# Convolution's up projections with x's two parts as one 512-column operand, and VectorE reading the taps from a sum in SBUF

## The chip, the cores and the metric

The kernel runs on one NeuronCore of a Trainium2 chip, in one launch. The metric is the device time of that core in microseconds, and lower is better. A profiled execution comes with a trace of every engine: TensorE (PE, its weight loads apart as PEld), VectorE (DVE), ScalarE (ACT), GpSimd (POOL) and the queue of SyncE (SP), which issues the loads of weights.

## What is computed

Two transformer-like blocks run on 256 rows of 1024 float32 values. The change touches one part of the first block, the convolutional feed-forward. With f the normalised rows (256 x 1024):

```python
def conv_ffn(h, w_up, conv_w, conv_b, w_down):
    u = h @ w_up                                   # 1024 -> 2 * 2816
    up = jnp.pad(u, ((0, 0), (CONV_WIDTH - 1, 0), (0, 0)))
    u = sum(up[:, i:i + T] * conv_w[i] for i in range(CONV_WIDTH)) + conv_b
    gate, val = jnp.split(u, 2, axis=-1)
    return (jax.nn.gelu(gate, approximate=True) * val) @ w_down
```

Before it in the first block lie two mixers and an output projection; after it the second block has two gated feed-forwards of the same width (ffn1 and ffn2) with a mixer between them, and a last gated projection. A product is taken in three parts to keep float32 accuracy: a weight w and an activation x are each split in a high and a low part, and w_hi x_hi + w_hi x_lo + w_lo x_hi is summed.

## The kernel before

**Weights.** All weights come as a stream of units of 1 MB (128 x 2048 float32). A ring of four slots holds them in `w_raw`, `w_hi` and `w_lo`. SP loads unit u when unit u-4 has been used by PE (`load`, L414). ScalarE copies it to `w_hi` (`split`, L1394), which also waits for that use; VectorE takes `w_raw - w_hi` into `w_lo` (`split`, L1832). PE starts a unit when its `w_lo` is there (`lo_split`). ScalarE and VectorE each work in one hand-written order: in step j of a stage they split unit j+2 first and then do the step's own work (`in_step`).

**Up projections.** `conv_up` has 22 units: 11 pairs, the even unit with 256 columns of the gate side, the odd unit with the same 256 columns of the value side. The first two units have a special order (`first_pair`), their result lies with rows on the partitions in banks 4 and 5, is copied by ScalarE to `gsig` (L1651) and turned by eight PE transposes (L1116) into banks 0 and 1. Each later unit goes through `unit_t`: for 2 column groups and 8 k-tiles three products of 256 columns (`mm3_t`, L597), 48 in all, into one bank, j % 4. Two tiles of 128 columns share a bank.

**The work behind a unit.** When PE has finished unit j, ScalarE writes the current row's tap and the bias of each of the two tiles from the bank (L1666) to `cgate` or `cval`. VectorE waits for both (L2292) and adds the taps one row back (L2295) and two rows back (L2301), reading the bank: four instructions. These then free the bank. After an odd unit ScalarE takes the gelu of the pair's gate (L1671), VectorE multiplies (`hid`, L2309), and GpSimd makes the high and low parts of the hidden tile (L538, L541). So in step j VectorE's order is: low split of unit j+2, four taps of unit j, and in an odd step the wait for gelu and `hid`. ScalarE's is: high split of unit j+2, two first taps of unit j, and in an odd step gelu, once VectorE's taps are done.

**The neighbours.** `conv_down` follows with 11 units through `unit_r` (L637) and a special order for the last two (L689), in banks 4 to 7. `ffn1` and `ffn2` do their up projections with `unit_b` (L624): x's high and low parts lie side by side in `x_both`, so w_hi is multiplied with both as one operand of 512 columns, and w_lo with the high part in 256 columns, into the same bank; 32 products per unit, two banks per unit, and VectorE adds a bank's two halves (L2335).

Of the kernel before, what the change touches and what calls it, by code (L numbers as in the profile page):

```python
# [25 lines left out]
ALU = mybir.AluOpType  # L26
# [139 lines left out]
def two_layers(nc, io, out):  # L166
# [21 lines left out]
    with ctx:  # L188
# [127 lines left out]
        row_fin = sb("row_fin", [P, D], F32, ff)  # L316
        ff.close()
# [275 lines left out]
        def _(pe):  # L593
# [509 lines left out]

            def up_pairs(name, taken_gate, taken_val, n):

                def body(j, it):
                    if it is None and j < 2:
                        return
                    pe.wait_ge(S(taken_val if j % 2 else taken_gate), at(j // 2 + 1, it, 2))
                    if it is None and j == 2:  # L1110
                        unit_t(FIRST[name] + j, it, 8, x_hi, x_lo, (j % 4,), 0)
                        pe.wait_ge(S("rows_out"), AGAIN["rows_out"][1] + 2)
                        for i in range(2):
                            for c in range(2):
                                for m in range(NHALF):
                                    tr = pe.transpose(pb[i][:, c * T + m * P:c * T + (m + 1) * P],  # L1116
                                                      gsig[:, m, i * T + c * P:i * T + (c + 1) * P], ident)
                        tr.then_inc(S("rows_turned"), 1)
                        for part in range(1, 4):
                            unit_t(FIRST[name] + j, it, 8, x_hi, x_lo, (j % 4,), part)  # L1120
# [5 lines left out]
            UP_BANKS = ((4, 5), (6, 7), (0, 1), (2, 3))  # L1126
# [34 lines left out]
            out_rows("conv_down", KF, h_hi, h_lo, ready=hidden_ready("conv"))  # L1161
# [225 lines left out]
        def _(act):  # L1387
# [90 lines left out]
            def out_squares(n, m):  # L1478
# [3 lines left out]
                for c in range(2):  # L1482
                    out_part(act, n, m, c)
                    done = merged[:, 4 * m + 2 * c:4 * m + 2 * c + 2, :] if n == 1 else (cgate, cval)[m][:, c, :, :]
                    act.activation(done.rearrange("p i n -> p (i n)"), pb[4 + 2 * m + c][:, :], ACT.Square,
# [160 lines left out]
            def conv_first_tap(j, it):  # L1646
# [174 lines left out]
        def _(dve):  # L1821
# [428 lines left out]
            def out_normed(n, row, row_sem, landed):  # L2250

                def out(m):
                    dve.wait_ge(S(row_sem), landed)
                    for c in range(2):
# [6 lines left out]
                        ins = dve.tensor_tensor(xn[:, m, cc], pb[4 + 2 * m + c][:, :], row[:, cc], ALU.mult)  # L2261
# [382 lines left out]
```

## Time and profile before

| | |
|---|---|
| median of 3 runs | 1089.06 us (1088.99 to 1089.53) |
| profiled execution | 1088.86 us, of which the trace spans 1087.1 us |
| mean granted TensorE clock | 0.994 |
| PE busy | 1065.9 us, 98% of the span |
| VectorE busy | 735.0 us, 68% |
| ScalarE busy | 513.9 us, 47% |
| GpSimd busy | 197.9 us, 18% |
| conv_up on PE | about 303 to 430.9 us |
| conv_down on PE | 430.9 to about 492 us |

A row of the trace has an instruction's start, its duration, engine, line and operands; in the timeline several instructions of one kind can stand in one row, with the time from the first's start to the last's end. An instruction of VectorE or ScalarE can begin a little before the one ahead of it on its engine is recorded as ended, so the distance between starts is what one adds to its engine's queue. Matmuls are pipelined and their ends are modelled.

### The profile page before, as it was taken

How to read it: one execution, taken by the hardware profiler on the slowest of the kernel's cores; microseconds unless marked ns; L12 is line 12 of the kernel's file. 1: busy time of each engine (PE TensorE's matmuls, PEld its weight loads, DVE VectorE, ACT ScalarE, POOL GpSimd, SP SyncE). 2: the span in 40 equal slices, each digit the busy share in tenths (PEclk: the TensorE clock that was granted, in tenths of full speed). 3: DMA queues.
4: the chain of work that ended last, by engine and by line, in shares of the span. 5: the costliest groups of instructions: out<-in, count | busy, mean ns of one | idle time of the engine just before them, and what ended most of it. 6: DMA issues, size and time to landing. Idle time of an engine off the chain costs nothing.

```text
span 1087.1 us, 19267 instructions
## 1 busy us (share of the span) xinstructions
PE 1065.9 (98%) x8012; PEld 943.6 (87%) x8012; DVE 735.0 (68%) x907; ACT 513.9 (47%) x602; POOL 197.9 (18%) x153
## 2 busy tenths in 40 slices
PE   7999999999999999999999999999999999999996
PEld 7978788999899999888888888889878898888885
DVE  6859555578678787547767644699856577675465
ACT  5373342554566555346434334644754544343353
POOL 2001262000002321000332400150400123322000
PEclk9989999999999999999999999999999999999998
DMA  8533323446465555555555555754433565555551
GB/s 282 192 117 117 118 80 118 120 165 230 156 207 170 184 193 183 193 166 193 182 179 184 189 194 180 257 162 156 159 117 102 178 223 187 183 186 191 194 193 39
DMA packets 125445, 185.36 MB, mean 171 GB/s; under 512 B 3200, under 2 KB 96944, under 8 KB 125376
## 3 DMA queue, kind: packets, MB, share of 16 engines
q1 hardware_dynamic: 123264, 177.60, 49.9%
q0 software_dynamic: 1968, 6.65, 1.9%
q8 instruction: 52, 0.85, 0.3%
q14 instruction: 17, 0.14, 0.0%
q10 hardware_dynamic: 144, 0.13, 0.0%
HBM read 183.31 MB, written 1.05 MB: 170 GB/s over the span
## 4 chain that ended last, share of the span: by engine, by line
PE 85%; DVE 7%; ACT 3%; DMA 2%; issue 2%; POOL 0%; SPq 0%; POOLq 0%; DVEq 0%; ACTq 0%
PE bank L637 26%; PE bank L624 21%; PE bank L597 20%; PE bank L689 4%; PE bank L767 3%; DVE w_lo L1832 2%; PE bank L912 2%; DVE xbc_f L2454 1%; PE bank L1362 1%; ACT w_hi L1394 1%; DMA w_raw<-in_w_out 1%; DMA w_raw<-in_ffn_w_up 1%; PE bank L716 1%; PE bank L1296 1%; PE bank L829 1%
## 5 line engine op out<-in xcount | busy, mean ns | idle before, releaser
L1832 DVE TENSOR_TENSOR w_lo<-w_raw,w_hi 128x2048 fp32r<-128x2048 f32 x167 | 392.8, 2361 | 187.5 <-ACT w_hi L1394 186.9
L1394 ACT ACTIVATE w_hi<-w_raw 128x2048 fp32r<-128x2048 f32 x166 | 316.4, 1916 | 149.4 <-DMA w_raw<-in_ffn_w_down 87.4
L597 PE MATMUL bank<-x_both,w_hi 128*128 128x256 f32 x1280 | 231.4, 283 | 0.2
L624 PE MATMUL bank<-x_both,w_hi 128*128 128x512 f32 x640 | 218.5, 394 | 0.0
L597 PEld LDWEIGHTS bank<-x_both,w_hi 128*128 128x128 f32 x1280 | 196.9, 189 | 1.8 <-issue 0.5
L597 PE MATMUL bank<-x_both,w_lo 128*128 128x256 f32 x640 | 180.3, 282 | 0.0
L624 PE MATMUL bank<-x_both,w_lo 128*128 128x256 f32 x640 | 166.1, 280 | 0.0
L624 PEld LDWEIGHTS bank<-x_both,w_hi 128*128 128x128 f32 x640 | 114.8, 188 | 20.5
L637 PE MATMUL bank<-w_hi,x_both 128*128 128x512 f32 x384 | 130.0, 406 | 0.1
L624 PEld LDWEIGHTS bank<-x_both,w_lo 128*128 128x128 f32 x640 | 120.5, 188 | 6.9
L597 PEld LDWEIGHTS bank<-x_both,w_lo 128*128 128x128 f32 x640 | 121.0, 189 | 0.0
L538 POOL CAST h_hi<-hid 128x512 f32 (+1 forms) x33 | 58.6, 1775 | 267.6 <-DVE hid L2341 135.1
L637 PEld LDWEIGHTS bank<-w_hi,x_both 128*128 128x128 f32 x384 | 73.2, 191 | 17.9 <-DVE w_lo L1832 0.5
L637 PE MATMUL bank<-w_hi,h_hi 128*128 128x512 f32 x216 | 84.9, 393 | 0.0
L637 PE MATMUL bank<-w_hi,h_lo 128*128 128x512 f32 x216 | 84.5, 391 | 0.0
L637 PE MATMUL bank<-w_lo,h_hi 128*128 128x512 f32 x216 | 83.8, 388 | 0.0
L637 PE MATMUL bank<-w_lo,x_both 128*128 128x512 f32 x192 | 76.4, 398 | 0.0
L481 POOL TENSOR_TENSOR norm_s<-norm_s 128x1 f32<-128x1 f32 x18 | 10.1, 560 | 282.1 <-DVE norm_s L1861 159.1
L1691 ACT ACTIVATE gate<-gate 128x512 f32<-128x512 f32 x20 | 12.6, 632 | 102.6 <-DVE gate L2335 102.6
L541 POOL TENSOR_TENSOR h_lo<-hid,h_hi 128x512 f32 (+1 forms) x33 | 51.3, 1553 | 4.7 <-POOL h_hi L538 3.9
L637 PEld LDWEIGHTS bank<-w_hi,h_lo 128*128 128x128 f32 x216 | 40.4, 187 | 9.5
L637 PEld LDWEIGHTS bank<-w_lo,h_hi 128*128 128x128 f32 x216 | 40.5, 188 | 8.9
(455 smaller groups left out, 1532.1 us busy)
## 6 DMA issues: line engine op xcount, KB each, us to landing
w_raw<-in_w_in SPq DMA_DIRECT2D x45, 1024.0 KB, 5.0
w_raw<-in_ffn_w_up SPq DMA_DIRECT2D x44, 1024.0 KB, 5.0
w_raw<-in_ffn_w_down SPq DMA_DIRECT2D x33, 1024.0 KB, 4.9
w_raw<-in_ffn_w_gate SPq DMA_DIRECT2D x22, 1024.0 KB, 5.1
w_raw<-in_w_out SPq DMA_DIRECT2D x12, 1024.0 KB, 4.9
w_raw<-in_w_branch_ret SPq DMA_DIRECT2D x4, 1024.0 KB, 5.1
w_raw<-in_ple_w_gate SPq DMA_DIRECT2D x4, 1024.0 KB, 5.0
w_raw<-in_w_branch_rw SPq DMA_DIRECT2D x2, 1024.0 KB, 5.8
```

The lines of the kernel that those rows point to most:

```text
L538: pool.tensor_copy(h_hi[:, bass.ds(at(2 * j, it, 8), 2), :], hid[:, b, :].rearrange("p (i n) -> p i n", i=2)).then_inc(S(name + "_hhi"), 1)
L541: pool.tensor_tensor(h_lo[:, bass.ds(at(2 * j, it, 8), 2), :], hid[:, b, :].rearrange("p (i n) -> p i n", i=2), h_hi[:, bass.ds(at(2 * j, ...
L597: mm = pe.matmul(dst, w[:, w_slot, c0:c0 + P], x, start=(first and n == 0), stop=(last and n == 2))
L624: mm = pe.matmul(dst, w, x, start=(k == 0 and n == 0), stop=(k == KD - 1 and n == 1))
L637: mm = pe.matmul(pb[banks[m][c]][:, :], x[:, k0 + k, m * P:(m + 1) * P], w[:, u % RING, o:o + 512], start=(k0 + k == 0 and n == 0), stop=( ...
L689: mm = pe.matmul(pb[banks[m][c]][:, :], x[:, k_all, m * P:(m + 1) * P], w[:, (u + i) % RING, o:o + 512], start=False, stop=(i == 1 and k = ...
L716: tr = pe.transpose(pb[first_bank + 2 * m + k // 4][:, k % 4 * P:(k % 4 + 1) * P], xn[:, m, k * P:(k + 1) * P], ident)
L767: return pe.matmul(pb[4 + m][:, i * T:(i + 1) * T], x[:, k, m * P:(m + 1) * P], w[:, (u + i) % RING, k * T:(k + 1) * T], start=start, stop ...
L912: mm = pe.matmul(pb[first_bank + q][64 * dst:64 * dst + 64, o:o + 64], left(q, m, t, src), right(q, m, t, src), start=True, stop=True)
L1394: act.activation(w_hi[:, u % RING, :], w_raw[:, u % RING, :], ACT.Copy).then_inc(hi_split, 1)
L1691: act.activation(gate[:, j // 2 % 2, :], gate[:, j // 2 % 2, :], ACT.Silu).then_inc(S(name + "_gate"), 1)
L1832: dve.tensor_tensor(w_lo[:, u % RING, :], w_raw[:, u % RING, :], w_hi[:, u % RING, :], ALU.subtract).then_inc(lo_split, 1)
```

## The change

`conv_up`'s units 2 to 21 go through `unit_b` instead of `unit_t`. A unit's result lies in two banks, each with w_hi x_hi + w_lo x_hi in its first 256 columns and w_hi x_lo in its last 256. ScalarE copies the last 256 columns of both banks into a tile in SBUF (`up_sum`, four of them in memory that `gsig` and `row_ple` don't need yet), VectorE adds the first 256 columns to it, and all three taps then read `up_sum` instead of a bank. ScalarE's first taps wait for that add. The transposes of the first pair move from within unit 2 to between units 2 and 3, into banks 6 and 7. `conv_down` moves from banks 4 to 7 to banks 0 to 3. The gelu and `hid` wait for the taps by another semaphore.

```diff
+        up_sum = [t.rearrange("p (i n) -> p i n", i=2) for t in (gsig[:, 0, 512:1024], gsig[:, 1, 512:1024],
+                                                                 row_ple[:, 0:512], row_ple[:, 512:1024])]
...
# PE, up_pairs
-                    if it is None and j == 2:
-                        unit_t(FIRST[name] + j, it, 8, x_hi, x_lo, (j % 4,), 0)
+                    if it is None and j == 3:
                         pe.wait_ge(S("rows_out"), AGAIN["rows_out"][1] + 2)
...
-                    else:
-                        unit_t(FIRST[name] + j, it, 8, x_hi, x_lo, (j % 4,))
+                    pe.wait_ge(S(taken_val if j % 2 else taken_gate), at(j // 2 + 1, it, 2))
+                    unit_b(FIRST[name] + j, it, UP_BANKS[j % 4])
                 first_pair(name, n, 3)
                 in_turns(pe, 2 * PAIRS, body, 1)
+                pe.wait_ge(S(taken_gate), PAIRS + 1)
+                pe.wait_ge(S(taken_val), PAIRS + 1)
...
-            out_rows("conv_down", KF, h_hi, h_lo, ready=hidden_ready("conv"))
+            out_rows("conv_down", KF, h_hi, h_lo, ready=hidden_ready("conv"), banks=OUT_FFN)
...
# ScalarE, conv_first_tap: step 1 copies the turned first pair, each later step its unit
+                    for i in range(2):
+                        for c in range(2):
+                            ins = act.activation(up_sum[i][:, c, :], bank(6 + i, 2)[:, c, :], ACT.Copy)
+                        ins.then_inc(S("conv_tap2"), 2)
                     first_tap(0, it)
                 else:
                     act.wait_ge(unit_used, at(FIRST["conv_up"] + j + 1, it, 4))
+                    if it is not None or j >= 4:
+                        act.wait_ge(S("conv_tap1"), at(4 * j - 12, it, 16))
+                    for c in range(2):
+                        ins = act.activation(up_sum[j % 4][:, c, :], pb[(4, 6, 0, 2)[j % 4] + c][:, T:2 * T], ACT.Copy)
+                    ins.then_inc(S("conv_tap2"), 2)
                 first_tap(j, it)
...
             def first_tap(j, it):
                 side, b = j % 2, j // 2 % 2
+                act.wait_ge(S("conv_vfree" if side else "conv_gfree"), at(j // 2 + 3, it, 2))
...
-                    act.activation((cval if side else cgate)[:, b, i, :], bank(j % 4, 2)[:, i, :], ACT.Identity,
+                    act.activation((cval if side else cgate)[:, b, i, :], up_sum[j % 4][:, i, :], ACT.Identity,
...
-                    act.wait_ge(S("conv_vfree"), at(j // 2 + 3, it, 2))
+                    act.wait_ge(S("conv_tap1"), at(4 * j + 4, it, 16))
...
# VectorE, conv_taps
+                else:
+                    dve.wait_ge(S("conv_tap2"), at(4 * j + (0 if j == 1 and it is None else 2), it, 16))
+                    for c in range(2):
+                        ins = dve.tensor_tensor(up_sum[j % 4][:, c, :], pb[(4, 6, 0, 2)[j % 4] + c][:, 0:T],
+                                                up_sum[j % 4][:, c, :], ALU.add)
+                    ins.then_inc(S("conv_vfree" if j % 2 else "conv_gfree"), 1)
                 taps(j, it)
...
-                dve.wait_ge(S("conv_tap2"), at(2 * j + 2, it, 8))
+                dve.wait_ge(S("conv_tap2"), at(4 * j + (6 if j == 0 and it is None else 4), it, 16))
...
-                    dve.scalar_tensor_tensor(out=c[:, b, i, 1:T], in0=bank(j % 4, 2)[:, i, 0:T - 1],
+                    dve.scalar_tensor_tensor(out=c[:, b, i, 1:T], in0=up_sum[j % 4][:, i, 0:T - 1],
...
-                    ins = dve.scalar_tensor_tensor(out=c[:, b, i, 2:T], in0=bank(j % 4, 2)[:, i, 0:T - 2],
+                    ins = dve.scalar_tensor_tensor(out=c[:, b, i, 2:T], in0=up_sum[j % 4][:, i, 0:T - 2],
```

## Rows read from the trace of the kernel before

**Rows 1.** The page, part 1: busy time, share of the span, instructions of each engine.

```profile
PE 1065.9 (98%) x8012; PEld 943.6 (87%) x8012; DVE 735.0 (68%) x907; ACT 513.9 (47%) x602; POOL 197.9 (18%) x153
```

**Rows 2.** The chain that ended last, in order of time: start us, us, what.

```profile
316.85 0.87 PE bank L1116 x8
...
339.19 91.75 PE bank L597 x768
430.94 49.46 PE bank L637 x216
...
511.93 106.39 PE bank L624 x608
```

**Rows 3.** Stretches: length, busy of PE, PEld, DVE, ACT, POOL; granted clock, DMA share, GB/s.

```profile
317.00:431.00 114.00, 113.97 (x956) 113.73 (x955) 89.80 (x115) 64.54 (x74) 27.69 (x20) 1.00 0.57 188
...
225.00:230.00 5.00, 4.09 (x36) 3.92 (x35) 5.00 (x5) 2.21 (x2) 0.00 (x0) 1.00 0.62 222
...
1070.00:1087.00 17.00, 7.90 (x52) 7.01 (x50) 11.27 (x24) 5.57 (x15) 1.21 (x2) 0.79 0.16 62
```

**Rows 4.** VectorE's timeline, two pairs in the loop: start us, us, instruction, idle before.

```profile
346.97 2.29 DVE L1832 TENSOR_TENSOR w_lo<-w_raw,w_hi 128x2048 fp32r<-128x2048 f32 x1 [0.95 <-ACT w_hi L1394]
...
357.10 2.29 DVE L1832 TENSOR_TENSOR w_lo<-w_raw,w_hi 128x2048 fp32r<-128x2048 f32 x1 [0.96 <-ACT w_hi L1394]
...
367.83 2.29 DVE L1832 TENSOR_TENSOR w_lo<-w_raw,w_hi 128x2048 fp32r<-128x2048 f32 x1 [0.96 <-ACT w_hi L1394]
370.04 0.87 DVE L2295 SCALAR_TENSOR_TENSOR cgate<-bank,cols,cgate 128x255 f32<-128x255 f32 x2
...
371.60 2.28 DVE L1832 TENSOR_TENSOR w_lo<-w_raw,w_hi 128x2048 fp32r<-128x2048 f32 x1
375.10 0.87 DVE L2295 SCALAR_TENSOR_TENSOR cval<-bank,cols,cval 128x255 f32<-128x255 f32 x2 [1.22 <-ACT cval L1666]
375.89 0.86 DVE L2301 SCALAR_TENSOR_TENSOR cval<-bank,cols,cval 128x254 f32<-128x254 f32 x2
377.61 0.69 DVE L2309 TENSOR_TENSOR hid<-gate,cval 128x512 f32<-128x512 f32 x1 [0.86 <-ACT gate L1671]
379.26 3.43 DVE L1832 TENSOR_TENSOR w_lo<-w_raw,w_hi 128x2048 fp32r<-128x2048 f32 x1 [0.96 <-ACT w_hi L1394]
```

**Rows 5.** ScalarE's timeline in the same stretch.

```profile
368.30 1.02 ACT L1666 ACTIVATE cgate<-bank,cols 128x256 f32<-128x256 f32 x2 [0.51 <-PE bank L597]
369.22 1.92 ACT L1394 ACTIVATE w_hi<-w_raw 128x2048 fp32r<-128x2048 f32 x1
373.94 1.02 ACT L1666 ACTIVATE cval<-bank,cols 128x256 f32<-128x256 f32 x2 [2.80 <-PE bank L597]
376.79 0.63 ACT L1671 ACTIVATE gate<-cgate 128x512 f32<-128x512 f32 x1 [1.83 <-DVE cval L2301]
377.32 1.90 ACT L1394 ACTIVATE w_hi<-w_raw 128x2048 fp32r<-128x2048 f32 x1
```

**Rows 6.** GpSimd's timeline: the low part of the hidden tile, two pairs.

```profile
367.82 3.46 POOL L541 TENSOR_TENSOR h_lo<-hid,h_hi 128x512 f32 x1 [0.16 <-POOL h_hi L538]
...
379.25 1.28 POOL L541 TENSOR_TENSOR h_lo<-hid,h_hi 128x512 f32 x1 [0.16 <-POOL h_hi L538]
```

**Rows 7.** VectorE's timeline where the stage begins and ends.

```profile
325.10 0.86 DVE L2301 SCALAR_TENSOR_TENSOR cval<-bank,cols,cval 128x254 f32<-128x254 f32 x2
...
436.20 5.29 DVE L1832 TENSOR_TENSOR w_lo<-w_raw,w_hi 128x2048 fp32r<-128x2048 f32 x2 [1.12 <-ACT w_hi L1394]
```

**Rows 8.** PE's timeline: conv_up's unit 2 begins.

```profile
315.26 0.39 PE L597 MATMUL bank<-x_both,w_hi 128*128 128x256 f32 x2
```

**Rows 9.** Groups of VectorE by line and shape, whole span: count, busy us, mean ns.

```profile
L1912 DVE SCALAR_TENSOR_TENSOR x_both<-bank,cols,x_both 128x128 fp32r<-128x128 f32 x80 | 22.1, 344 | 5.7 <-ACT x_both L1442 5.7
...
L2295 DVE SCALAR_TENSOR_TENSOR cval<-bank,cols,cval 128x255 f32<-128x255 f32 x22 | 9.6, 476 | 3.5 <-ACT cval L1666 3.2
...
L1972 DVE SCALAR_TENSOR_TENSOR pm<-act_w,cols,psh 128x256 f32<-128x256 f32 x14 | 6.2, 482 | 0.2
```

More of the change, by code:

```diff
@@ L1102, in _ @@
             out_rows("mix_out", 8, x_hi, x_lo, ready=lambda j: pe.wait_ge(S("merged_lo"), j + 1))
+            UP_BANKS = ((4, 5), (6, 7), (0, 1), (2, 3))
             def up_pairs(name, taken_gate, taken_val, n):
@@ L1115, in body @@
                                 for m in range(NHALF):
-                                    tr = pe.transpose(pb[i][:, c * T + m * P:c * T + (m + 1) * P],
+                                    tr = pe.transpose(pb[6 + i][:, c * T + m * P:c * T + (m + 1) * P],
                                                       gsig[:, m, i * T + c * P:i * T + (c + 1) * P], ident)
                         tr.then_inc(S("rows_turned"), 1)
-                        for part in range(1, 4):
-                            unit_t(FIRST[name] + j, it, 8, x_hi, x_lo, (j % 4,), part)
-                    else:
-                        unit_t(FIRST[name] + j, it, 8, x_hi, x_lo, (j % 4,))
+                    pe.wait_ge(S(taken_val if j % 2 else taken_gate), at(j // 2 + 1, it, 2))
+                    unit_b(FIRST[name] + j, it, UP_BANKS[j % 4])
                 first_pair(name, n, 3)
                 in_turns(pe, 2 * PAIRS, body, 1)
-            UP_BANKS = ((4, 5), (6, 7), (0, 1), (2, 3))
+                pe.wait_ge(S(taken_gate), PAIRS + 1)
+                pe.wait_ge(S(taken_val), PAIRS + 1)
             def up_both(name, n):
@@ L1484, in out_squares @@
                     done = merged[:, 4 * m + 2 * c:4 * m + 2 * c + 2, :] if n == 1 else (cgate, cval)[m][:, c, :, :]
-                    act.activation(done.rearrange("p i n -> p (i n)"), pb[4 + 2 * m + c][:, :], ACT.Square,
+                    act.activation(done.rearrange("p i n -> p (i n)"), pb[(4 if n == 1 else 0) + 2 * m + c][:, :], ACT.Square,
                                    scale=1.0 / 32, accum_out=norm_s[:, 8 + 2 * m + c:9 + 2 * m + c]
@@ L2260, in out @@
                                                      op1=ALU.add).then_inc(S("post_ms"), 1)
-                        ins = dve.tensor_tensor(xn[:, m, cc], pb[4 + 2 * m + c][:, :], row[:, cc], ALU.mult)
+                        ins = dve.tensor_tensor(xn[:, m, cc], pb[(0 if n else 4) + 2 * m + c][:, :], row[:, cc], ALU.mult)
                     link(ins)
@@ L2284, in conv_taps @@
                     ahead(FIRST["conv_up"] + 2)
+                    for i in range(2):
+                        dve.wait_ge(S("conv_tap2"), 2 * i + 2)
+                        dve.sem_inc(S("conv_vfree" if i else "conv_gfree"), 1)
                     taps(0, it)
+                else:
[4 more added lines that the diff above has]
+                    ins.then_inc(S("conv_vfree" if j % 2 else "conv_gfree"), 1)
                 taps(j, it)
@@ L2299, in taps @@
                     tile = at(22 * side + j // 2 * 2 + i + COL["conv1_w"], it, 4)
[L2300 to L2301 removed]
+                    dve.wait_ge(S("conv_tap1"), at(4 * j + i + 1, it, 16))
+                    dve.scalar_tensor_tensor(out=c[:, b, i, 2:T], in0=up_sum[j % 4][:, i, 0:T - 2],
                                                    scalar=cols[:, bass.ds(tile, 1)], in1=c[:, b, i, 2:T],
[L2303 to L2304 removed]
+                                                   op0=ALU.mult, op1=ALU.add).then_inc(S("conv_tap1"), 1)
                 if side:
                     dve.wait_ge(S("conv_gelu"), at(j // 2 + 1, it, 2))
[L2307 removed]
+                    dve.wait_ge(S("conv_tap1"), at(4 * j + 4, it, 16))
                     dve.wait_ge(S("conv_hlo"), at(j // 2 + 1, it, 2))
```

6 lines of the change are left out of this document (removed).

## The prediction

> **What bounds the kernel now.** The page's busy times come first [rows 1]: PE is at work in 98% of the span, VectorE in 68%. So a microsecond counts where PE gains or loses it, and a shorter queue of any other engine counts only where PE would wait for it. The chain of work in order of time then says what conv_up is made of [rows 2]: one unbroken piece of PE, 768 products in 91.75 us, which is 16 units of 48 or 5.73 us per unit. In the same view ffn1, which already has the form that conv_up is to get, does 608 products, 19 units of 32, in 106.39 us: 5.60 us per unit. Both forms send 768 columns through PE for each pair of weight parts, which is why they are so near. conv_down takes 49.46/9 = 5.50 us per unit.
>
> The next view is by stretch [rows 3]: over conv_up's 114 us VectorE is busy 89.8 us, 79%. That leaves a fifth. Whether it can be used depends on order, so I read the timelines of VectorE and ScalarE against each other [rows 4, 5]. The reader is to see the loop between the two. After an odd unit's last tap (376.75) gelu starts 0.04 later and ScalarE's split at 377.32; VectorE's split waits for that and starts at 379.26, 2.51 us after the last tap. From there VectorE runs split (2.21 from start to next start), four taps (1.56), split (2.21), four taps (1.65 to their end). That is 10.14 us per pair if PE asks for nothing, and it is what the trace has from 346.97 to 357.10: 10.13 us, a pair in which VectorE never waited for PE. PE needs 11.47 per pair. The slack is 1.3 us per pair, and it shows as the idle 1.22 before the value taps at 375.10.
>
> **What each part of the change costs.**
>
> *PE's units.* 20 units at 5.60 in place of 5.73 give 20 x 0.134 = 2.7 us, if PE stays the bound.
>
> *The loop, which I take to decide.* In each unit VectorE now does two adds before its taps, then must wait until ScalarE has done both first taps, because these read the sum. Before, ScalarE's first taps ran beside VectorE's split. Nothing else stands in VectorE's order between add and taps, so it idles. Four terms, per unit:
> - two adds of 256 elements, bank plus SBUF. No such add is in the trace; the nearest are the taps, which read a bank and SBUF, 476 ns each [rows 9], two of them 0.86 from first start to last end [rows 4]. Bounds for one add: 344 ns, an operation of this kind with 128 columns [rows 9], and 0.69, a product of 512 columns [rows 4]. I take 0.86 for two, as columns and operands are those of a tap.
> - from VectorE's end to ScalarE's start 0.04, as between last tap and gelu [rows 4, 5].
> - two first taps 1.02 [rows 5].
> - from their end to VectorE's taps 0.14 (374.96 to 375.10), taken as 0.15.
>
> Sum 2.07 us per unit, 4.14 per pair. In the even step one thing more: ScalarE starts its next split 0.92 after its first tap (368.30 to 369.22), needs 1.91, and VectorE's taps are done 0.14 before it, so the split is late by 0.14. A pair costs 10.13 + 4.14 + 0.14 = 14.41 us. PE at 5.60 needs 11.20, so PE waits for weights' low parts in every pair.
>
> *ScalarE's copies.* Two per unit, 0.92 of its queue like two first taps. They lie before VectorE's adds and beside its split: after gelu ScalarE splits until 2.47 and copies until about 3.4 while VectorE's split goes until 4.72; in the odd step they end 1.3 before VectorE's split does. Nothing. Without that cover they would cost 0.92 per unit. A unit copied in step j has been done by PE over 6 us before, since PE took it up two steps earlier.
>
> *The taps' operands.* From bank and SBUF to SBUF and SBUF: 476 against 482 ns [rows 9]. 80 of them make half a microsecond, left in the bounds.
>
> *GpSimd's share.* VectorE's split after an odd unit takes 2.29 when it starts ahead of GpSimd's low part of the hidden tile, which then takes 3.46, and 3.43 when GpSimd starts 0.01 ahead and has its normal 1.28 [rows 4, 6]. Such splits stand ten times in this loop, the last one for conv_down's third unit; before, six of the ten were long, by 1.01, 1.15, 1.16, 0.95, 0.96 and 0.80, 6.0 us together (the last in a row of two splits, 5.29 against 4.49 [rows 7]). Before, PE's slack took them up. Now they are on the path, and both starts still hang on gelu by the same distances: plus 6.0. Bounds: none long, 0; all ten by 1.15, 11.5.
>
> The Trainium skill, page "SBUF — State Buffer", section "SBUF: two separate sides", names this: VectorE with two SBUF inputs and GpSimd share one port pair, held for a whole instruction by whoever starts first. By that rule, which the 2.29/3.46 and 3.43/1.28 support, the taps are now exposed too, as they weren't while they read a bank. Each collision would be bounded by 1.28 us, so at most one per pair or 13 us more. I leave it out of the sum: GpSimd, blocked by the split, is done 1.3 us after it, and the taps start 2.07 after it.
>
> *PE's transposes.* The same eight, 0.87 us [rows 2], between units 2 and 3 and not within unit 2. PE pays the same; what depends on them starts later. Unit 2 begins at 315.26 [rows 8], ends at 320.86, the transposes end at 321.73. Four copies (3 x 0.46 + 0.56 = 1.94) end at 323.7, ScalarE's taps of unit 0 let VectorE start at 324.8, and eight taps of units 0 and 1 end at 324.8 + 1.56 + 1.65 = 328.0. Before it was 325.96 [rows 7].
>
> *Banks of conv_down, gelu's wait.* conv_down may start when units 18 and 19 have been added up, which is earlier than its weights are there; the norm behind it reads banks 0 to 3 in place of 4 to 7 in the same order. The gelu waits for the same last tap as before. SP's loads come when PE has used a slot, so later, at 1 MB per 7.2 us. All nothing.
>
> **The sum.** Last tap of unit 1 at 328.0. The first pair has no even split (unit 4 is split in step 1): hid and copies are done at 329.65, adds until 330.5, ScalarE's taps until 331.6; ScalarE's split of unit 5 runs 331.5 to 333.4, VectorE's until 335.6, then 2.07 and taps of 1.65: 339.4. Nine pairs of 14.41 lead to 469.1, the last tap of unit 21. VectorE's split for conv_down's third unit is done 2.51 + 2.21 = 4.72 later, at 473.8; the two units before it have been eaten up by then (PE gets them at 4.72 and 10.7 in the last pair). From there VectorE has only splits to do and PE is the bound again. Before, PE started that unit at 430.94 + 2 x 5.50 = 441.9 [rows 2]. So 31.9 us later, plus 6.0 for GpSimd's share: 37.9. All later stages are moved as a whole. The profiled execution took 1088.86 (the median of the runs is 0.2 above): 1088.9 + 37.9 = 1126.8 us.
>
> **The rivals.**
> - *Work, not order, decides.* Counted as work alone, VectorE's pair is 2 x 2.21 + 2 x 0.8 + 2 x 1.56 + 0.6 for hid = 9.8 us, under PE's 11.2. Were VectorE's waits to fall together with others, PE would stay the bound and only its 2.7 us would remain: 1086.2, faster. It decides if the loop stays under 11.2 per pair, that is if the change adds under 1.1 and not 4.3. For it: the loop has slack now. Against it: both engines work strictly in order, and the 10.13 us pair shows the loop as a sum.
> - *Part of the wait is hidden.* If VectorE's wait for ScalarE's first taps (1.21 per unit) weren't paid, pairs would cost 12.0 and the end come 9 x 2.4 + 2.4 = 24 us earlier: 1103. Nothing in the code puts work there.
> - *PE's clock.* PE will pause some 2.8 us once in each pair, and behind the first load no such pause is on the trace. A stretch with PE at work 4.09 of 5 us has clock 1.00, the last one, 7.90 of 17, has 0.79 [rows 3]. Halved throughout, a unit would take 11.2 us, 20 x 5.5 = 109 more than before: 1198. Halved for a few microseconds after each pause it costs nothing, as a unit is wanted by ScalarE over 6 us after PE's end. The Trainium skill, "TensorE: Matmul & The Clock Gate", section "HAM oscillation", has kernels that fall to half clock after each pause; by it this would be the case, yet the stretch at 4.09 of 5 stayed at 1.00.
> - *The change doesn't do what it says.* If units 2 to 21 took PE no less time, nothing in my sum moves, as PE isn't the bound.
>
> **Chances.** Loop as worked out 0.84 (1116 to 1138); work decides 0.05; part hidden 0.06; clock 0.03; 0.02 for no change, a balance of gain and a short wait. What a measurement of this kernel can tell from no change is 0.2%, 2.2 us. Faster 0.05, same 0.02, slower 0.93. The range takes the likeliest case's bounds: no long split 1120.8, and adds at 344 ns another 5 less (40 x 0.13), 1116; all ten long 1132.3, and adds and taps dearer by 0.15 us per add, 6 more, 1138.
>
> **What the profile after would show.** In conv_up VectorE's rows repeat every 14.4 us, with 1.2 idle before the first of four taps in every unit, put down to ScalarE's first tap; adds of about 0.47; PE waiting on VectorE's low split, about 0.4 and 2.8 us in turn, with ScalarE no longer waiting for PE. conv_down's third unit starts near 480, later stages keep their lengths. I'm wrong if pairs repeat at 11.2 (the first rival), if they are well under 14 with less idle before the taps, or if PE's products lengthen to twice.

## The result, and the profile after

| | before | after |
|---|---|---|
| median of the runs | 1089.03 us (1086.24 to 1089.53, 4 runs) | 1128.60 us (1127.66 to 1130.73, 4 runs) |
| the profiled execution | 1088.86 us | 1128.52 us |
| its span | 1087.1 us | 1126.7 us |
| mean granted clock | 0.994 | 0.986 |

The kernel became slower: after to before is 1.0379 [1.0360, 1.0398]. The two profiled executions differ by 39.66 us, where 37.9 was forecast (1126.8 us against 1128.6). The page's first part answers to [rows 1]: PE does the same work in fewer and wider instructions, 7692 for 8012, and its share falls from 98% to 95%.

```profile
PE 1073.7 (95%) x7692; PEld 933.6 (83%) x7692; DVE 752.5 (67%) x947; ACT 528.1 (47%) x646; POOL 188.9 (17%) x153
```

The chain of work in order of time answers to [rows 2]. conv_down's long piece, which began at 430.94, begins now with its third unit at 482.15, since the chain no longer runs through conv_up's products but through VectorE. ffn1 takes 105.64 us, where it took 106.39; in the kernel of the first experiment, which has neither copies nor adds, it takes 105.64 as well.

```profile
482.15 38.70 PE bank L639 x168
...
552.38 105.64 PE bank L626 x608
```

VectorE's timeline shows the loop that took PE's place (start us, duration us, instruction, idle before and what ended it). It answers to [rows 4, 7]; one pair of the loop stands nearly whole, from the split at 370.21 to the one at 385.85.

```profile
324.72 0.87 DVE L2320 SCALAR_TENSOR_TENSOR cval<-gsig,cols,cval 128x254 f32<-128x254 f32 x2
...
328.80 1.12 DVE L2314 SCALAR_TENSOR_TENSOR cgate<-row_ple,cols,cgate 128x255 f32<-128x255 f32 x2 [1.16 <-ACT cgate L1677]
...
335.54 0.87 DVE L2320 SCALAR_TENSOR_TENSOR cval<-row_ple,cols,cval 128x254 f32<-128x254 f32 x2
...
368.40 0.69 DVE L2327 TENSOR_TENSOR hid<-gate,cval 128x512 f32<-128x512 f32 x1 [0.70 <-ACT gate L1682]
370.21 3.25 DVE L1843 TENSOR_TENSOR w_lo<-w_raw,w_hi 128x2048 fp32r<-128x2048 f32 x1 [1.12 <-ACT w_hi L1395]
373.39 0.74 DVE L2303 TENSOR_TENSOR gsig<-bank,gsig 128x256 f32<-128x256 f32 x2
375.62 0.88 DVE L2314 SCALAR_TENSOR_TENSOR cgate<-gsig,cols,cgate 128x255 f32<-128x255 f32 x2 [1.49 <-ACT cgate L1677]
376.41 0.87 DVE L2320 SCALAR_TENSOR_TENSOR cgate<-gsig,cols,cgate 128x254 f32<-128x254 f32 x2
377.31 2.29 DVE L1843 TENSOR_TENSOR w_lo<-w_raw,w_hi 128x2048 fp32r<-128x2048 f32 x1
379.52 0.75 DVE L2303 TENSOR_TENSOR gsig<-bank,gsig 128x256 f32<-128x256 f32 x2
381.68 0.88 DVE L2314 SCALAR_TENSOR_TENSOR cval<-gsig,cols,cval 128x255 f32<-128x255 f32 x2 [1.42 <-ACT cval L1677]
...
385.85 3.27 DVE L1843 TENSOR_TENSOR w_lo<-w_raw,w_hi 128x2048 fp32r<-128x2048 f32 x1 [1.11 <-ACT w_hi L1395]
...
475.55 0.87 DVE L2320 SCALAR_TENSOR_TENSOR cval<-gsig,cols,cval 128x254 f32<-128x254 f32 x2
```

The reader is to see three things. The pair takes 385.85 - 370.21 = 15.64 us; before, PE's 11.47 set it. VectorE stands idle 1.49 and 1.42 us between its adds and its taps, both put down to ScalarE's first taps, where before it never waited for them unless they in turn waited for PE. And the split after an odd unit is long in every pair and not in six of ten: 3.24 to 3.27 us for 2.29, and 3.08 to 3.10 in the last three.

ScalarE's timeline in the same pair answers to [rows 5]. Its first tap now starts after VectorE's adds are done (373.39 + 0.74 = 374.13) and not beside a split.

```profile
367.73 0.63 ACT L1682 ACTIVATE gate<-cgate 128x512 f32<-128x512 f32 x1 [1.85 <-DVE cval L2320]
368.27 1.91 ACT L1395 ACTIVATE w_hi<-w_raw 128x2048 fp32r<-128x2048 f32 x1
370.08 0.63 ACT L1667 ACTIVATE gsig<-bank 128x256 f32<-128x256 f32 x2
374.38 1.09 ACT L1677 ACTIVATE cgate<-gsig,cols 128x256 f32<-128x256 f32 x2 [3.67 <-DVE gsig L2303]
```

GpSimd's timeline answers to [rows 6]: it starts 0.17 us ahead of VectorE's split at 370.21 and keeps its own 1.28.

```profile
370.04 1.28 POOL L543 TENSOR_TENSOR h_lo<-hid,h_hi 128x512 f32 x1 [0.16 <-POOL h_hi L540]
```

PE's timeline shows where it begins [rows 8] and the long pause that it makes in each pair from 342.22 on, before the even unit. In three of the pairs (after the pauses at 342.22, 389.18 and 420.47) a second pause of 0.28 to 0.30 us stands before the odd unit.

```profile
313.49 0.39 PE L626 MATMUL bank<-x_both,w_hi 128*128 128x512 f32 x1
...
342.22 0.51 PE L626 MATMUL bank<-x_both,w_hi 128*128 128x512 f32 x1 [3.41 <-DVE w_lo L1843]
...
357.87 0.80 PE L626 MATMUL bank<-x_both,w_hi 128*128 128x512 f32 x1 [3.67 <-DVE w_lo L1843]
...
373.52 0.50 PE L626 MATMUL bank<-x_both,w_hi 128*128 128x512 f32 x1 [2.82 <-DVE w_lo L1843]
```

**Where the 39.66 us are.** Unit 2 begins 1.77 us earlier than before (313.49 against 315.26; nothing ahead of it was changed, and in the thirteen traces of this case it begins anywhere from 311.88 to 315.52, so this is the spread of executions and no effect of the change). conv_down's third unit begins 40.2 us later (482.15 against about 441.94). From there to the end of the span it is 644.55 us against 645.16. So from unit 2 to that unit it takes 42.0 us more, and this is what the change costs there; 1.77 ahead of it and 0.6 behind it go off again.

### The profile page after: what moved, and what is told of

Its sections match the earlier page's. It is cut to its first block, busy times and chain, and to the rows that moved or that the text cites. A ratio compares the mean times of both kernels' runs of the same rounds, so it can differ in the third digit from the quotient of the medians.

```text
span 1126.7 us, 18749 instructions
## 1 busy us (share of the span) xinstructions
PE 1073.7 (95%) x7692; PEld 933.6 (83%) x7692; DVE 752.5 (67%) x947; ACT 528.1 (47%) x646; POOL 188.9 (17%) x153
## 4 chain that ended last, share of the span: by engine, by line
PE 49%; DVE 5%; ACT 1%; issue 1%; DMA 1%; POOL 0%; POOLq 0%; DVEq 0%; ACTq 0%
PE bank L626 20%; PE bank L639 19%; PE bank L691 3%; DVE w_lo L1843 2%; PE bank L769 2%; DVE xbc_f L2472 1%; PE bank L1363 1%; DMA w_raw<-in_ffn_w_up 1%; PE bank L599 1%; PE bank L1297 0%; PE bank L1343 0%; PE bank L718 0%; PE bank L1321 0%; ACT w_hi L1395 0%; PE bank L1178 0%
## 5 line engine op out<-in xcount | busy, mean ns | idle before, releaser
L626 PE MATMUL bank<-x_both,w_hi 128*128 128x512 f32 x960 | 336.6, 401 | 27.8 <-DVE w_lo L1843 27.8
L626 PEld LDWEIGHTS bank<-x_both,w_hi 128*128 128x128 f32 x960 | 176.7, 192 | 62.6 <-DVE w_lo L1843 28.7
L626 PEld LDWEIGHTS bank<-x_both,w_lo 128*128 128x128 f32 x960 | 184.6, 192 | 9.8
L599 PE MATMUL bank<-x_both,w_hi 128*128 128x256 f32 x640 | 116.7, 284 | 0.2
L599 PEld LDWEIGHTS bank<-x_both,w_hi 128*128 128x128 f32 x640 | 98.5, 189 | 1.6 <-issue 0.6
L599 PEld LDWEIGHTS bank<-x_both,w_lo 128*128 128x128 f32 x320 | 60.5, 189 | 0.0
L639 PEld LDWEIGHTS bank<-w_hi,h_hi 128*128 128x128 f32 x216 | 41.0, 190 | 14.0 <-issue 5.6
```

What stands on the lines that cost most here:

```text
L599: mm = pe.matmul(dst, w[:, w_slot, c0:c0 + P], x, start=(first and n == 0), stop=(last and n == 2))
L626: mm = pe.matmul(dst, w, x, start=(k == 0 and n == 0), stop=(k == KD - 1 and n == 1))
L639: mm = pe.matmul(pb[banks[m][c]][:, :], x[:, k0 + k, m * P:(m + 1) * P], w[:, u % RING, o:o + 512], start=(k0 + k == 0 and n == 0), stop=( ...
```

## The experiments

Each ratio is to the kernel before, run beside it on the same chip; a difference of two ratios times about 1088 us is what lies between two versions. The edits are against the changed kernel, except for the first.

### The form alone

The kernel before gets the 512-column products on eight banks, with the transposes and conv_down's banks moved as in the change, and no copies and adds: ScalarE's and VectorE's taps read the first half of a bank, so that w_hi x_lo is left out.

```diff
-                        unit_t(FIRST[name] + j, it, 8, x_hi, x_lo, (j % 4,))
+                    unit_b(FIRST[name] + j, it, UP_BANKS[j % 4])
...
-                    dve.scalar_tensor_tensor(out=c[:, b, i, 1:T], in0=bank(j % 4, 2)[:, i, 0:T - 1],
+                    dve.scalar_tensor_tensor(out=c[:, b, i, 1:T], in0=half(j, i, it, 0, T - 1),
```

> The new form of the products alone: the kernel before with conv_up's units as 512 plus 256 columns on two banks, no copies and no adds; first taps and taps read the first 256 columns of the banks, so the part w_hi x_lo of the up projection is left out. My theory: VectorE's loop is as long as before (10.1 us per pair), PE stays the bound at 5.60 us per unit, so 20 x 0.134 = 2.7 us faster than the kernel before, near 1086.4. Rival (the loop of VectorE and ScalarE isn't what decides, PE's new form itself is dear, by its two banks or by ScalarE and VectorE reading beside it): well over 1095.

Measured: 1086.65 us, ratio 0.9989 [0.9978, 0.9999], so 1.2 us faster, of 2.7 expected. The chain of this kernel puts conv_down's start at 429.25 (before: 430.94), with unit 2 starting at 315.52 (before: 315.26): conv_up is shorter by 1.95 us.

```profile
339.99 89.26 PE bank L624 x512
429.25 49.44 PE bank L637 x216
```

The same piece of PE begins behind a pause, its only one in this stage:

```profile
339.99 0.51 PE L624 MATMUL bank<-x_both,w_hi 128*128 128x512 f32 x1 [1.19 <-DVE w_lo L1836]
```

The stretch 340 to 420 (length, busy of PE, PEld, DVE, ACT, POOL, granted clock, DMA share, GB/s) has PE at work for all of its 80 us:

```profile
340.00:420.00 80.00, 80.00 (x460) 70.47 (x461) 67.31 (x82) 43.72 (x50) 17.69 (x14) 1.00 0.57 185
```

What follows: 512 products, 16 units of 32, in 89.26 us are 5.58 us per unit, so the form gains 20 x 0.155 = 3.1 us, a little more than expected. 1.2 of them are lost again in the pause at 339.99: the split that PE waits for there took 3.3 us, one of those beside GpSimd, and PE with its shorter units was there before it. No loss comes from the form. All of it lies in adding up the halves.

### The wait between add and first taps

ScalarE's first tap reads the bank in place of the sum, and no longer waits for VectorE's add; the current row's tap leaves out the other half. VectorE waits for the first taps ahead of its adds instead of behind them. Adds, copies and later taps stay, with the same reads.

```diff
-                act.wait_ge(S("conv_vfree" if side else "conv_gfree"), at(j // 2 + 3, it, 2))
+                if it is None and j < 2:
+                    act.wait_ge(S("conv_vfree" if side else "conv_gfree"), at(j // 2 + 3, it, 2))
...
-                    act.activation((cval if side else cgate)[:, b, i, :], up_sum[j % 4][:, i, :], ACT.Identity,
+                    act.activation((cval if side else cgate)[:, b, i, :], (up_sum[j][:, i, :] if it is None and j < 2 else
+                                                                        pb[(4, 6, 0, 2)[j % 4] + i][:, T:2 * T]), ACT.Identity,
...
-                    dve.wait_ge(S("conv_tap2"), at(4 * j + (0 if j == 1 and it is None else 2), it, 16))
+                    dve.wait_ge(S("conv_tap2"), at(4 * j + 4, it, 16))
```

> The changed kernel with ScalarE's first taps taken from the bank's last 256 columns instead of the sum, so that they don't wait for VectorE's add (the current row's tap leaves out the other 256 columns of its bank). Copies, adds and all instructions stay. My theory: the wait between add and taps (1.49 and 1.42 us per pair in the changed kernel) is on the path, less some 0.1 each for VectorE's own wait on its add; pairs 15.64 to about 12.9, and 9.5 pairs make 26 us: near 1102. Rival (VectorE's added work decides): no more than a few us, over 1120.

Measured: 1105.97 us, ratio 1.0162 [1.0139, 1.0185]. VectorE's timeline of this kernel:

```profile
365.67 3.27 DVE L1845 TENSOR_TENSOR w_lo<-w_raw,w_hi 128x2048 fp32r<-128x2048 f32 x1 [1.12 <-ACT w_hi L1395]
368.87 0.74 DVE L2305 TENSOR_TENSOR gsig<-bank,gsig 128x256 f32<-128x256 f32 x2
369.76 0.88 DVE L2317 SCALAR_TENSOR_TENSOR cgate<-gsig,cols,cgate 128x255 f32<-128x255 f32 x2 [0.15 <-DVE gsig L2305]
```

The idle before the taps fell from 1.49 to 0.15, and the pair (from the split before, at 352.66) from 15.64 to 13.01. (1.0379 - 1.0162) x 1088 = 23.6 us, of some 26 expected: this one wait is over half of the loss.

### The price of an add and of a copy

Each add is done twice, the first time into a row that nobody reads then; in the other kernel each copy is.

```diff
+                    for c in range(2):
+                        dve.tensor_tensor(row_fin[:, c * T:(c + 1) * T], pb[(4, 6, 0, 2)[j % 4] + c][:, 0:T],
+                                          up_sum[j % 4][:, c, :], ALU.add)
```

```diff
+                    for c in range(2):
+                        act.activation(row_fin[:, c * T:(c + 1) * T], pb[(4, 6, 0, 2)[j % 4] + c][:, T:2 * T], ACT.Copy)
```

> The changed kernel with each pair of adds done twice (first into a tile that nothing reads yet), 0.74 us more of VectorE per unit. My theory: VectorE's order is the path in every unit, so 20 x 0.74 = 14.8 us more: near 1143. Rival (waits of VectorE take up added work): under 5 us more.

> The changed kernel with ScalarE's pair of copies done twice per unit, 0.54 us more of ScalarE per unit. My theory: the copies lie beside VectorE's split (they end over 1 us before it), nothing waits for them: within 2 us of the changed kernel, 1128.6. Rival (copies are on the path, or the added reads of the banks hinder others): 20 x 0.54 = 10.8 us more, 1139.

Measured: adds twice 1142.81 us, ratio 1.0510 [1.0482, 1.0539], 14.3 us above the changed kernel's 1.0379; copies twice 1132.64 us, ratio 1.0395 [1.0369, 1.0422], whose interval holds 1.0379; in its VectorE timeline the pair is 15.65 us (356.87 to 372.52), as in the changed kernel. In VectorE's timeline with the adds twice a further pair of them starts 0.66 after the first, and the pair of units took 16.95 us (355.79 to 372.74), 1.31 more:

```profile
372.74 3.25 DVE L1843 TENSOR_TENSOR w_lo<-w_raw,w_hi 128x2048 fp32r<-128x2048 f32 x1 [1.11 <-ACT w_hi L1395]
375.92 0.74 DVE L2303 TENSOR_TENSOR row_fin<-bank,gsig 128x256 f32<-128x256 f32 x2
376.58 0.74 DVE L2306 TENSOR_TENSOR gsig<-bank,gsig 128x256 f32<-128x256 f32 x2
```

What VectorE does in this loop is paid in full; ScalarE's copies are covered, even twice.

### GpSimd's share

GpSimd's low part of the hidden tile waits until VectorE's split is done.

```diff
+                    if name == "conv":
+                        pool.wait_ge(lo_split, at(FIRST["conv_up"] + 2 * j + 5, it, 8))
                     pool.tensor_tensor(h_lo[:, bass.ds(at(2 * j, it, 8), 2), :],
```

> The changed kernel with one wait added on GpSimd: the low part of a hidden tile starts only when VectorE's next split is done. My theory: all ten long splits after an odd unit (3.08 to 3.27 us) return to 2.29, GpSimd's 1.28 us fall beside the adds, ten times 0.95 is 9.5 us: near 1119. Rival (the long splits are hidden behind another wait, or the lock then falls on the taps): within 2 us of the changed kernel, or slower.

Measured: 1119.49 us, ratio 1.0287 [1.0263, 1.0310], 10.0 us less than the changed kernel. VectorE's timeline has two splits a pair apart; both take 2.29, and the pair is 14.69:

```profile
366.74 2.29 DVE L1845 TENSOR_TENSOR w_lo<-w_raw,w_hi 128x2048 fp32r<-128x2048 f32 x1 [1.11 <-ACT w_hi L1397]
...
381.43 2.29 DVE L1845 TENSOR_TENSOR w_lo<-w_raw,w_hi 128x2048 fp32r<-128x2048 f32 x1 [1.11 <-ACT w_hi L1397]
```

So the long splits cost some 10 us and not the 6.0 of the sum. By the trace of the changed kernel it is seven times 0.96 and three times 0.8, 9.1 us together.

### PE's clock

PE's pauses are filled with products of no use into a bank that the next unit clears, first too many (32 in the even steps, 4 in the odd ones), then 12 and 1. All other work is as in the changed kernel.

```diff
                     pe.wait_ge(S(taken_val if j % 2 else taken_gate), at(j // 2 + 1, it, 2))
+                    if it is not None:
+                        for _ in range(12 if j % 2 == 0 else 1):
+                            pe.matmul(pb[UP_BANKS[j % 4][0]][:, 0:P], ident, ident, start=True, stop=True)
```

> The changed kernel with small products of PE (32 of 128 columns ahead of each even unit in the loop, 4 ahead of each odd one, into a bank that the unit then overwrites) between taking the banks and waiting for the low part, so that PE doesn't pause. The granted clock, 0.93 in this stage after each 3.7 us pause, should return to near 1.00. My theory: PE's slower products after a pause are hidden, as ScalarE takes up a unit over 6 us after PE's end: no change, within 2 us of the changed kernel, 1128.6. Rival (the slow clock is part of the loss): each even unit is up to 1.4 us shorter, nine of them up to 12 us: near 1117.

> The run with PE kept at work once more, with fewer products: in e4 32 of them took some 7.3 us of PE ahead of an even unit, twice the pause and more, and ScalarE then waited for PE. Now 12 ahead of each even unit in the loop (about 2.7 us, the pause is 2.8 to 3.7) and 1 ahead of each odd one. The clock of the stage should be well above 0.93. My theory: no change, within 2 us of the changed kernel (1.0379 times the kernel before). Rival (the slow clock is part of the loss): up to 12 us less.

Measured with 32 and 4: 1151.99 us, ratio 1.0586 [1.0561, 1.0612], a miss and no test of the clock. PE's timeline of this kernel has the reason: 32 such products, recorded as 64, took 7.30 us, 0.228 each and twice the pause of 2.7 to 3.7; so PE was late and became the bound.

```profile
363.32 7.30 PE L1124 MATMUL bank<-consts 128*128 128x128 f32 x64
```

Its ScalarE timeline shows it waiting for PE:

```profile
376.31 0.66 ACT L1670 ACTIVATE gsig<-bank 128x256 f32<-128x256 f32 x2 [5.80 <-PE bank L626]
```

Measured with 12 and 1: 1129.44 us, ratio 1.0393 [1.0378, 1.0408], with 1.0379 at its edge: no change that these runs can tell. The stretch 340 to 460 of this kernel (columns as above, the granted clock third from the end):

```profile
340.00:460.00 120.00, 109.81 (x663) 96.51 (x663) 83.85 (x119) 57.04 (x84) 13.17 (x14) 0.99 0.40 132
```

The changed kernel's same stretch, and five short ones within it:

```profile
340.00:460.00 120.00, 95.05 (x487) 80.50 (x488) 83.88 (x116) 57.06 (x84) 13.23 (x15) 0.93 0.39 131
...
342.30:347.70 5.40, 5.40 (x32) 4.75 (x32) 3.88 (x7) 3.43 (x5) 0.00 (x0) 1.00 0.19 65
...
358.00:360.40 2.40, 2.40 (x8) 2.11 (x9) 0.92 (x4) 1.67 (x3) 0.00 (x0) 0.50 0.32 113
...
361.20:370.00 8.80, 8.80 (x53) 7.66 (x52) 5.75 (x10) 4.32 (x7) 0.61 (x1) 1.00 0.36 120
...
370.80:373.40 2.60, 0.00 (x0) 0.00 (x0) 2.60 (x2) 0.00 (x0) 0.52 (x1) 1.00 0.49 158
...
374.80:376.80 2.00, 2.00 (x8) 1.71 (x7) 1.18 (x3) 2.00 (x3) 0.00 (x0) 0.50 0.14 49
```

The granted clock was at the lower level (0.50, 1.2 GHz) behind the pause of 3.67 us and behind that of 2.82, but behind the one of 3.41 us it stayed at 1.00. Of the eight units behind a long pause in this stretch five had a mean clock of 0.67 to 0.71 over their first 5.2 us, and three had 1.00 (pauses of 3.41, 2.70 and 2.67 us). So the length of the pause alone doesn't decide. The second pause of 0.3 us stands only where the clock stayed up, as the even unit is then done earlier. Filling the pauses lifted the mean from 0.93 to 0.99, and the pair stayed at 15.64 us (353.38 to 369.02). The clock fell, and it cost nothing.

### The same instructions in another order

In each step copies and adds now stand ahead of the splits of the weights, not behind them, and the taps stay where they were. ScalarE's first taps then find the sum ready, and run beside VectorE's split as before the change.

```diff
                 def step(j, it):
+                    if first:
+                        first(j, it)
...
-            in_step("conv_up", conv_taps, 1)
+            in_step("conv_up", conv_taps, 1, added)
```

> The changed kernel with another order in each step: ScalarE copies unit j ahead of its split of unit j+2, VectorE adds unit j ahead of its split, so that ScalarE's first taps run beside VectorE's split. Same instructions. My theory: the loop per pair becomes gelu start 0.57 + copies 0.54 + split 1.90 + 0.04, then split 2.21, taps 1.56, adds 0.75, split 2.21, taps 1.65, plus 0.75 for the collision with GpSimd: 12.2 us instead of 15.64; 9.5 pairs make 32 us: near 1096. Rival (work, not order): within a few us of the changed kernel.

Measured: 1095.04 us, ratio 1.0061 [1.0041, 1.0081]. VectorE's timeline:

```profile
361.99 2.73 DVE L1847 TENSOR_TENSOR w_lo<-w_raw,w_hi 128x2048 fp32r<-128x2048 f32 x1 [1.00 <-ACT w_hi L1395]
364.64 0.87 DVE L2322 SCALAR_TENSOR_TENSOR cgate<-gsig,cols,cgate 128x255 f32<-128x255 f32 x2
...
373.90 2.74 DVE L1847 TENSOR_TENSOR w_lo<-w_raw,w_hi 128x2048 fp32r<-128x2048 f32 x1 [0.99 <-ACT w_hi L1395]
```

No idle before the taps, and a pair of 11.91 us. With not one instruction less, (1.0379 - 1.0061) x 1088 = 34.6 us of the loss are gone. Most of the loss hangs on the order, not on the amount of work.

The next kernel also puts off gelu and the gated product by a step, so that VectorE needn't wait for them: gelu stands behind ScalarE's next split, the product behind VectorE's.

```diff
-                if side:
+            def gelu(j, it):
...
+                elif j % 2 == 0:
+                    hidden(j - 1, it)
+                taps(j, it)
```

> The order of e7 (copies and adds ahead of the splits), and besides gelu and the hidden product of a pair wait until the next even step, gelu behind ScalarE's split and ahead of its first taps, the product behind VectorE's split and ahead of its taps. Same instructions. My theory: no wait of VectorE for gelu or for the split behind it is left; its work per pair, 4.42 for splits, 1.5 adds, 3.2 taps, 0.6 product and up to 1.0 by GpSimd, 10.7 us, is under PE's 11.2: PE is the bound again, the time is that of the kernel before less up to 2.7 us and plus 1 to 2 us for the later start: 1085 to 1088. Rival (VectorE's work and small waits already fill the pair): 12 us per pair or more, 1093 and up.

Measured: 1092.29 us, ratio 1.0039 [1.0018, 1.0061], where 1085 to 1088 us was expected: a miss of 4 us and more. VectorE's and GpSimd's timelines show what took its place: taps of 0.87 now take 1.23 and 1.93.

```profile
363.13 1.23 DVE L2329 SCALAR_TENSOR_TENSOR cgate<-gsig,cols,cgate 128x255 f32<-128x255 f32 x2
364.28 1.93 DVE L2335 SCALAR_TENSOR_TENSOR cgate<-gsig,cols,cgate 128x254 f32<-128x254 f32 x2
```

```profile
363.39 0.69 POOL L540 CAST h_hi<-hid 128x512 f32 x1 [9.11 <-DVE hid L2344]
364.24 1.30 POOL L543 TENSOR_TENSOR h_lo<-hid,h_hi 128x512 f32 x1 [0.16 <-POOL h_hi L540]
```

The gated product is now followed by taps, so GpSimd's high and low part fall on them: 363.39 to 365.54 on taps from 363.13 to 366.21. Was that the cause? In the last kernel of this line ScalarE makes the high part and VectorE the low one, and GpSimd has nothing to do in conv_up.

```diff
+            def hidden_lo(j, it):
+                b = j // 2 % 2
+                two = bass.ds(at(j // 2 * 2, it, 4), 2)
+                dve.wait_ge(S("conv_hhi"), at(j // 2 + 1, it, 2))
+                dve.tensor_tensor(h_lo[:, two, :], hid[:, b, :].rearrange("p (i n) -> p i n", i=2), h_hi[:, two, :],
+                                  ALU.subtract).then_inc(S("conv_hlo"), 1)
```

> The order of e8, and GpSimd does nothing in conv_up: ScalarE makes the high part of the hidden tile, VectorE the low part, both in the even step behind their taps. In e8 VectorE's taps, two operands in SBUF, were stretched beside GpSimd from 0.88 and 0.87 to 1.23 and 1.93 us, 1.4 us per pair. My theory: VectorE's work is 4.42 splits + 1.3 adds + 3.2 taps + 0.6 + 0.6 = 10.1 us per pair and nothing stretches it, so PE is the bound at 11.2 and the stage is as fast as in e1: within 2 us of the kernel before, 1085 to 1088. Rival (waits, not the collisions, keep e8 above PE's bound): 1091 or more.

Measured: 1089.21 us, ratio 1.0015 [1.0000, 1.0030]. VectorE's timeline and the stretch 340 to 420:

```profile
368.96 2.29 DVE L1862 TENSOR_TENSOR w_lo<-w_raw,w_hi 128x2048 fp32r<-128x2048 f32 x1 [0.70 <-ACT w_hi L1396]
371.77 0.87 DVE L2348 SCALAR_TENSOR_TENSOR cgate<-row_ple,cols,cgate 128x255 f32<-128x255 f32 x2
372.56 0.87 DVE L2354 SCALAR_TENSOR_TENSOR cgate<-row_ple,cols,cgate 128x254 f32<-128x254 f32 x2
```

```profile
340.00:420.00 80.00, 80.00 (x458) 69.71 (x457) 72.44 (x115) 56.62 (x86) 0.00 (x0) 1.00 0.58 189
```

No tap is stretched, though VectorE has one operation more per pair than in the kernel just above, and PE is at work without a pause in this stretch. So the stretched taps came from GpSimd's work beside them. By time the two kernels are 2.6 us apart, and their intervals overlap, so this rests on the traces. PE still pauses 1.33 us before its unit at 332.52 and 2.03 us before conv_down's first unit, at 441.18, where the kernel before has no pause. The change can thus be carried at a loss of 0 to 3.3 us, by the interval. It isn't a gain: not one of these versions with copies and adds beats the kernel before, and the form alone, 1.2 us faster, shows how little there was to win.

### The loops written out

In ScalarE's and VectorE's loops over conv_up all steps are written out, so that no address is worked out in a register. The trace of the changed kernel has a register operation of 74 ns on ScalarE's queue at the line of the first tap, 32 times, only in the steps inside the loop. In the last steps, outside it, the first tap starts 0.03 after the adds (467.70 against 466.93 + 0.74), in the loop 0.25.

```diff
-            in_step("conv_up", conv_first_tap, 1)
+            in_step("conv_up", conv_first_tap, 5)
...
-            in_step("conv_up", conv_taps, 1)
+            in_step("conv_up", conv_taps, 5)
```

> The changed kernel with ScalarE's and VectorE's loops over conv_up written out, so that tile addresses are constants and not worked out in registers. In the changed kernel's loop ScalarE's first tap starts 0.24 us after VectorE's add ends, in the steps written out ahead of and behind the loop 0.03. My theory: the register operation stands behind the wait and is paid in each of 16 units; VectorE's idle before its taps falls from 1.49 and 1.42 to 1.17 in each: 16 x 0.29 = 4.6 us less, near 1124. Rival (the 0.24 are the latency of the signal): no change.

Measured: 1125.78 us, ratio 1.0349 [1.0334, 1.0364], 3.3 us less than the changed kernel, of 4.6 expected. VectorE's and ScalarE's timelines:

```profile
371.53 0.74 DVE L2304 TENSOR_TENSOR gsig<-bank,gsig 128x256 f32<-128x256 f32 x2
373.43 0.88 DVE L2315 SCALAR_TENSOR_TENSOR cgate<-gsig,cols,cgate 128x255 f32<-128x255 f32 x2 [1.16 <-ACT cgate L1678]
```

```profile
372.31 1.09 ACT L1678 ACTIVATE cgate<-gsig,cols 128x256 f32<-128x256 f32 x2 [3.44 <-DVE gsig L2304]
```

ScalarE starts 0.04 after the adds' end (371.53 + 0.74 = 372.27), VectorE idles 1.16 in both units of a pair for 1.49 and 1.42, and the pair is 15.20 us (353.16 to 368.36) for 15.64. The idle time fell by 0.59 per pair and the pair only by 0.44, as VectorE's split after an even unit starts 0.11 later behind its taps than in the changed kernel (1.01 from 359.05 to 360.06, for 0.90). That writing the loop out brings this is shown; that the 74 ns operation is all of it is not, as it is a third of the 0.21.

## Why the prediction held, and where it missed

The direction, the mechanism and nearly the size were as forecast. Its sum comes out 1.8 us short of the profiled execution's, and part of that closeness is luck. The sum puts the cost between unit 2 and conv_down's third unit at 37.9 us, and there it was 42.0, 4.1 more; 1.77 of these were hidden by an execution in which unit 2 happened to begin earlier, and 0.6 by the stages behind. Step by step:

- **PE's unit, 5.60 for 5.73, 2.7 us if PE is the bound.** Nearly right as to the products: 5.58 in the form alone, 3.1 us. What it left out is that PE with shorter units runs into one of the long splits once and pauses 1.19 us, so that conv_up was 1.95 us shorter, and the time 1.2 by the ratio. In the changed kernel it moved nothing, as said.
- **The loop becomes the bound.** Shown: the one wait is worth 23.6 us, the order of the adds 34.6, and doubled adds cost 14.3.
- **The pair, 14.41 us.** It took 15.64, and the rows at 370.21 to 385.85 give the terms. First split to adds 3.18 for 2.21: GpSimd, plus 0.97. Adds to taps 2.23 and 2.16 for 2.07: plus 0.25 together. The rest was as predicted: taps and the late split 1.69 for 1.70, the second split 2.21, last taps, gelu and the way to the next split 4.17 for 4.16. 14.41 + 0.97 + 0.25 = 15.63.
- **Within the 2.07.** Two adds took 0.74 and not 0.86, the start of ScalarE 0.25 and not 0.04, its taps 1.09 and not 1.02 (they read SBUF now, and a bank before). The failed choice is the start: the 0.04 was read from gelu, and the first tap in the loop has a start of its own. The written-out loops show it.
- **GpSimd's share, plus 6.0 from six of ten.** Mis-sized: all ten splits were long, 9.1 us by the trace; taking the collision away brought 10.0. The step that failed is that "both starts still hang on gelu by the same distances". They hang on gelu, but VectorE's gated product starts 0.67 after gelu (367.73 to 368.40), where it was 0.82 [rows 4, 5]; VectorE's split starts 2.48 after it, as before. So GpSimd is ahead by 0.17 in every pair of the loop. The count of six of ten mixed two cases: before, GpSimd was ahead by 0.16 to 0.36 us in four pairs, and these four were long; in the other six the two starts were within 0.01 us of each other, and GpSimd won two of them. Why the gated product starts 0.15 sooner in the loop isn't shown. The bound of 11.5 held it.
- **ScalarE's copies cost nothing.** Shown by doing them twice.
- **The taps' operands, bank to SBUF.** 0.88 and 0.87 in the loop, as the sum assumed, and one collision ahead of it: the taps at 328.80 took 1.12 us, with GpSimd's low part from 327.95 to 329.24. So the rule that was weighed there, of the Trainium skill's page "SBUF — State Buffer", section "SBUF: two separate sides", is real for the taps too, and the trace agrees with it where they are brought beside GpSimd: with gelu put off, the two rows of two taps took 1.23 and 1.93 us for 0.87 each. Before the change, GpSimd's low part ran on from the split's end at 370.12 to 371.28 beside taps that read a bank, and these kept 0.87 [rows 4, 6]. In the changed kernel's loop GpSimd is done at 371.32 and the taps start at 375.62, so the two don't meet.
- **PE's pauses and clock.** Forecast were 0.4 and 2.8 us in turn. The long one came in every pair from 342.22 on, 2.4 to 3.7 us, and the short one, 0.3, in three pairs, where the clock stayed up. The forecast said that "behind the first load no such pause is on the trace", and the row of 225 to 230 spoke for full speed: what was drawn from them missed, as the clock fell to 0.50 behind most of the long pauses. The other half of the step, that a few microseconds at half clock cost nothing, is shown by filling the pauses. The rule of the Trainium skill's page "TensorE: Matmul & The Clock Gate", section "HAM oscillation", that a kernel can drop after each pause, agrees with this trace in part: it dropped behind five of eight. The trace doesn't bear out the price of 109 us, which would need the slow level throughout.
- **The ends.** Unit 1's last tap was forecast for 328.0 and came at 325.6, 1.77 of that because unit 2 started so much earlier; unit 3's was 10.8 later and not 11.4; conv_down's third unit was ready 5.7 after the last tap and not 4.7, the long split once more. These and nine pairs of 15.56 lead to conv_down's third unit at 482.15, for the forecast's 479.8 with GpSimd's share.

The rival that part of the wait is hidden, 1103, is refuted by the idle time of 1.49 and 1.42 in every pair, and the kernel in which that wait is taken away comes near its figure, at 1105.97 us. The rival that work decides, 1086.2, is refuted in the changed kernel, yet it names what is reached once the order is mended: with adds first and nothing on GpSimd a pair is 11.1 to 11.3 us (11.30 from 357.66 to 368.96), PE's own time.

What stays open: why executions differ by 3.6 us at the start of unit 2 with the same code ahead of it, why VectorE's gated product follows gelu 0.15 sooner in the changed loop, and why ffn1 is 0.75 us shorter. No run was made for any of them.

## What to carry to other kernels

Where two engines that work in order hand a unit to and fro, write their steps as one loop and add it up before splitting an operation between them: here every handover that had nothing queued beside it was paid whole, in every turn, and a busy share of 79% didn't show it. If an operation must be added, first look for the place in the order where its result is ready before it is wanted; here the same instructions in another order took back 34.6 of the 41 us. And a collision between two engines that hangs on a tenth of a microsecond isn't to be carried over by its count from the kernel before: here a start that moved by 0.15 us turned six long splits of ten into ten, and a wait added on GpSimd turned them into none.

## What the runs showed of the hardware

- A first tap of ScalarE in a loop started 0.24 to 0.25 us after the instruction that released it, and 0.03 to 0.04 where the loop was written out.
- PE fell to the half clock behind pauses of 3.67 and of 2.82 us and stayed at full clock behind pauses of 3.41, 2.70 and 2.67 us, and in the pause before 373.52 the granted clock still read 1.00.
- A float32 product of 128 columns is recorded as two and took 0.228 us (7.30 us for 32).
- VectorE's taps with two operands in SBUF took 1.12 (at 328.80), 1.23 and 1.93 us for 0.87 beside GpSimd's work; taps with one in a bank kept 0.87 beside it.
